# The read-out of the sample states in two jobs between the gate products, instead of in one behind them

## The diff under test

The one read-out job `GY` becomes two, `GY0` and `GY1`, each over four channel groups. On TensorE they stand behind `gate2` and `gate5`, ahead of `YT`; on ScalarE and VectorE their evacuations move to matching places among the gates, ahead of the split of the output weights. Both write the same halves of a bank pair as before, each its own columns, and each job's small products are 16 and 128. The number of jobs grows by one.

```diff
--- before.py
+++ after.py
@@ -61,8 +61,8 @@
              for i in range(TILES)]
 TILE_AT = [J_WKV + sum(map(len, TILE_JOBS[:i])) for i in range(TILES)]
 J_STO = TILE_AT[-1] + len(TILE_JOBS[-1])
-SMP_JOBS = ("s0t0", "s0t1", "s0t2", "s0t3", "Q", "M", "tV", "tBK", "bonus", "P2", "XT2", "gate0", "gate1", "gate2", "gate3",
-            "gate4", "gate5", "gate6", "gate7", "YT", "GY", "A0", "tG", "A1", "U", "YU", "smean", "A2", "A3", "svar", "SS0",
+SMP_JOBS = ("s0t0", "s0t1", "s0t2", "s0t3", "Q", "M", "tV", "tBK", "bonus", "P2", "XT2", "gate0", "gate1", "gate2", "GY0",
+            "gate3", "gate4", "gate5", "GY1", "gate6", "gate7", "YT", "A0", "tG", "A1", "U", "YU", "smean", "A2", "A3", "svar", "SS0",
             "A4", "A5", "SS1", "SS2", "A6", "A7", "SS3", "TO0", "B0", "B1", "TO1", "TO2", "B2", "B3", "TO3", "B4", "B5",
             "norm1", "B6", "B7")
 J_SMP = J_STO + 1
@@ -976,29 +976,36 @@
             wait_emptied(pe, js("P2"))
             s_dve(pe, "XT1")
             square("XT2", SM["P2"], SM["XT"])
+            def state_parts(e):
+
+                j, gs = js(f"GY{e}"), range(4 * e, 4 * e + 4)
+                wait_free(pe, j)
+                if e == 0:
+                    wait_emptied(pe, js("tV"))
+                    wait_emptied(pe, js("s0t3"))
+                for g in gs:
+                    for p in range(2):
+                        n = 2 * g + p
+                        mm = nc.tensor.matmul(bank(j, 1)[p * HD:(p + 1) * HD, g * NS:(g + 1) * NS],
+                                              SM["UV"][NS:2 * NS, n * HD:(n + 1) * HD], SM["NT"][NS:2 * NS, p, g, :],
+                                              start=True, stop=True)
+                for g in gs:
+                    for b in range(NB):
+                        for p in range(2):
+                            ch = slice(p * HD, (p + 1) * HD)
+                            out = bank(j, 0)[ch].rearrange("p (x a n) -> p x a n", x=2, a=KT)
+                            mm = nc.tensor.matmul(out[:, :, g, b * DS:(b + 1) * DS], S0T[b // 2][ch, g, b % 2, :],
+                                                  SM["AR"][ch, g, :, b * DS:(b + 1) * DS], start=True, stop=True)
+                mm.then_inc(filled, 2)
+
             for m in range(KT):
                 gate(m)
+                if m in (2, 5):
+                    state_parts(m // 3)
             pe_turn_y(pe, TILES - 1, js("YT"))
-
-            j = js("GY")
-            wait_free(pe, j)
-            wait_emptied(pe, js("tV"))
-            wait_emptied(pe, js("s0t3"))
-            for n in range(NH):
-                g, p = n // 2, n % 2
-                mm = nc.tensor.matmul(bank(j, 1)[p * HD:(p + 1) * HD, g * NS:(g + 1) * NS],
-                                      SM["UV"][NS:2 * NS, n * HD:(n + 1) * HD], SM["NT"][NS:2 * NS, p, g, :],
-                                      start=True, stop=True)
-            for g in range(KT):
-                for b in range(NB):
-                    for p in range(2):
-                        ch = slice(p * HD, (p + 1) * HD)
-                        out = bank(j, 0)[ch].rearrange("p (x a n) -> p x a n", x=2, a=KT)
-                        mm = nc.tensor.matmul(out[:, :, g, b * DS:(b + 1) * DS], S0T[b // 2][ch, g, b % 2, :],
-                                              SM["AR"][ch, g, :, b * DS:(b + 1) * DS], start=True, stop=True)
-            mm.then_inc(filled, 2)
             pe_out_unit(pe, "A0")
-            wait_emptied(pe, js("GY"))
+            wait_emptied(pe, js("GY0"))
+            wait_emptied(pe, js("GY1"))
             j = js("tG")
             pe_transposes(pe, j, [(bank(j, g // 4)[0:NS, (g % 4) * P:(g % 4 + 1) * P], SM["GT"][:, g, :])
                                   for g in range(KT)])
@@ -1464,10 +1471,21 @@
             eng.wait_ge(gate_lo, 1)
             act(GHX[32:32 + LG - P], GHL[GR, 1, :], ACT.Copy).then_inc(gate_hi, 1)
             act_centred_squares(eng, TILES - 1)
-            for m in range(4):
+            def state_part(e):
+
+                j, gs = js(f"GY{e}"), slice(4 * e, 4 * e + 4)
+                wait_filled(eng, j)
+                act(SM["GT"][:, gs], bank(j, 1)[:, 0:KT * NS].rearrange("p (a b) -> p a b", a=KT)[:, gs], ACT.Copy)\
+                    .then_inc(emptied[j % 4], 1)
+
+            for m in range(3):
                 gate(m)
             act_root_squares(eng, TILES - 1)
-            for m in range(4, KT):
+            state_part(0)
+            for m in range(3, 6):
+                gate(m)
+            state_part(1)
+            for m in range(6, KT):
                 gate(m)
             act_turned_y(eng, TILES - 1, js("YT"))
 
@@ -1478,9 +1496,6 @@
             act_wo_split(eng, 0)
             for k in range(KT):
                 high(0, k)
-            j = js("GY")
-            wait_filled(eng, j)
-            act(SM["GT"][:], bank(j, 1)[:, 0:KT * NS].rearrange("p (a b) -> p a b", a=KT), ACT.Copy).then_inc(emptied[j % 4], 1)
             act_copy_out(eng, js("tG"), rows2(SM["G"][:]), both(js("tG"))[0:NS])
             act_wo_split(eng, 1)
             j = js("U")
@@ -2163,17 +2178,27 @@
                 biased(0, k)
             dve_square_sums(eng, TILES - 1)
             dve_scale(eng, TILES - 1)
-            for k in range(KT):
+            need("DC")
+
+            def state_part(e):
+
+                j, gs = js(f"GY{e}"), slice(4 * e, 4 * e + 4)
+                wait_emptied(eng, j, 0)
+                kinds = bank(j, 0).rearrange("p (x a n) -> p x a n", x=2, a=KT)[:, :, gs]
+                nc.vector.tensor_copy(R[:, gs, tok], kinds[:, 1])
+                tt(A["GT"][:, gs], A["GT"][:, gs], kinds[:, 0], ADD).then_inc(emptied[j % 4], 1)
+
+            for k in range(3):
+                gated(0, k)
+            state_part(0)
+            for k in range(3, 6):
+                gated(0, k)
+            state_part(1)
+            for k in range(6, KT):
                 gated(0, k)
             dve_wo_split(eng, 0)
             for k in range(KT):
                 low(0, k)
-            need("DC")
-            j = js("GY")
-            wait_emptied(eng, j, 0)
-            kinds = bank(j, 0).rearrange("p (x a n) -> p x a n", x=2, a=KT)
-            nc.vector.tensor_copy(R[:, :, tok], kinds[:, 1])
-            tt(A["GT"][:], A["GT"][:], kinds[:, 0], ADD).then_inc(emptied[j % 4], 1)
 
             def decayed(q):
                 st = S0T[q][:]
@@ -2191,7 +2216,8 @@
             dve_wo_out(eng, "A0", "A1")
             dve_wo_split(eng, 1)
             wait_filled(eng, js("YU"))
-            wait_emptied(eng, js("GY"))
+            wait_emptied(eng, js("GY0"))
+            wait_emptied(eng, js("GY1"))
             tt(R[:, :, tok], R[:, :, tok], s8(js("YU")), ADD).then_inc(emptied[js("YU") % 4], 2)
             sample_mean()
             decayed(0)
```

## The computation

```python
def wkv7_scan(S0, r, decay, k, v, a_vec, b_vec):
    def step(S, inp):
        r_t, w_t, k_t, v_t, a_t, b_t = inp
        sa = jnp.einsum('bhvk,bhk->bhv', S, a_t)
        S = S * w_t[:, :, None, :] + sa[..., None] * b_t[:, :, None, :] + v_t[..., None] * k_t[:, :, None, :]
        return S, jnp.einsum('bhvk,bhk->bhv', S, r_t)
...
    g = jax.nn.sigmoid(xg @ g1) @ g2
...
    y = ((y - mu) * lax.rsqrt(var + GN_EPS)).reshape(B, T, D) * gn_w + gn_b
    y = (y + bonus.reshape(B, T, D)).astype(x.dtype)
    out = (y * g) @ w_o
```

## The kernel as it stood

| | before |
|---|---|
| median of 3 runs | 1404.22 us (1404.02 to 1405.74) |
| span of the profiled execution | 1400.3 us |
| TensorE busy | 1352.9 us (97%) |
| VectorE busy | 898.2 us (64%) |
| ScalarE busy | 659.3 us (47%) |
| chain that ended last | TensorE 91%, VectorE 4%, ScalarE 2% |

### Its profile

How to read it: one execution, slowest core, us unless ns; L and a number is a source line. 1 busy time by engine, 2 the same in 40 slices (tenths; PEclk the granted TensorE clock), 3 DMA queues, 4 the chain that set the end, 5 groups by cost and what they waited for, 6 DMA issues and landing times.

```text
span 1400.3 us, 33514 instructions
## 1 busy us (share of the span) xinstructions
PE 1352.9 (97%) x14880; PEld 1315.6 (94%) x14880; DVE 898.2 (64%) x1170; ACT 659.3 (47%) x893; POOL 29.3 (2%) x28
## 2 busy tenths in 40 slices
PE   6999998999999898999999999999999999999998
PEld 4899998988989898999999999999999999999997
DVE  6855258696976658576556667756677767555553
ACT  3533236464655545464444544434544545543443
POOL 0000002020110000000000000000000000000000
PEclk8999999999999989999999999999999999999999
DMA  4323200000041213675555544454555555546551
GB/s 129 109 92 111 76 1 4 3 3 3 3 56 37 69 62 95 187 232 188 186 181 181 172 161 151 157 167 159 168 184 165 177 169 178 168 160 185 167 165 64
DMA packets 178704, 172.41 MB, mean 123 GB/s; under 512 B 22656, under 2 KB 176584, under 8 KB 178562
## 3 DMA queue, kind: packets, MB, share of 16 engines
q1 hardware_dynamic: 178562, 170.28, 38.6%
HBM read 165.09 MB, written 5.18 MB: 122 GB/s over the span
## 4 chain that ended last, share of the span: by engine, by line
PE 91%; DVE 4%; ACT 2%; issue 1%; DMA 0%; ACTq 0%; SPq 0%; DVEq 0%
PE ps L1096 55%; PE ps L601 11%; PE ps L682 7%; PE ps L647 4%; PE ps L630 2%; PE ps L849 1%; PE ps L1121 1%; PE ps L858 1%; PE ps L695 1%; PE ps L801 1%; PE ps L997 1%; DVE wkv_P1T L2006 1%; PE ps L923 1%; PE ps L763 1%; PE ps L717 1%
## 5 line engine op out<-in xcount | busy, mean ns | idle before, releaser
L1288 ACT ACTIVATE w_hi<-w_raw 128x1024 fp32r<-128x1024 f32 x272 | 273.3, 1053 | 450.1 <-PE ps L1096 417.0
L1750 DVE TENSOR_TENSOR w_lo<-w_raw,w_hi 128x1024 fp32r<-128x1024 f32 x272 | 321.1, 1222 | 60.5 <-ACT w_hi L1288 60.2
L1096 PE MATMUL ps<-hidden_hi,w_hi 128*128 128x256 f32 (+1 forms) x1024 | 297.7, 291 | 0.1
L1096 PE MATMUL ps<-xs_hi,w_hi 128*128 128x256 f32 (+1 forms) x1024 | 296.4, 289 | 0.0
L1096 PE MATMUL ps<-hidden_lo,w_hi 128*128 128x256 f32 (+1 forms) x1024 | 295.8, 289 | 0.0
L1096 PE MATMUL ps<-xs_lo,w_hi 128*128 128x256 f32 (+1 forms) x1024 | 295.6, 289 | 0.0
L1096 PE MATMUL ps<-hidden_hi,w_lo 128*128 128x256 f32 (+1 forms) x1024 | 294.3, 287 | 0.0
L1096 PE MATMUL ps<-xs_hi,w_lo 128*128 128x256 f32 (+1 forms) x1024 | 294.2, 287 | 0.0
L1096 PEld LDWEIGHTS ps<-hidden_hi,w_hi 128*128 128x128 f32 x1024 | 193.0, 188 | 2.1 <-DVE hidden_lo L2431 1.8
L1096 PEld LDWEIGHTS ps<-hidden_lo,w_hi 128*128 128x128 f32 x1024 | 192.9, 188 | 0.3
L1096 PEld LDWEIGHTS ps<-xs_hi,w_hi 128*128 128x128 f32 x1024 | 192.8, 188 | 0.2
(11 more groups left out here) (370 smaller groups left out, 1926.4 us busy)
## 6 DMA issues: line engine op xcount, KB each, us to landing
w_raw<-in_ffn_w SPq DMA_DIRECT2D x128, 1024.0 KB, 5.2
w_raw<-in_rwkv_w_rkv SPq DMA_DIRECT2D x12, 1024.0 KB, 5.4
w_raw<-in_rwkv_w_o SPq DMA_DIRECT2D x8, 1024.0 KB, 5.0
x_rows<-in_x_prompt SPq DMA_DIRECT2D x4, 512.0 KB, 5.3
smp_state_rows<-in_state_wkv SPq DMA_DIRECT2D x8, 256.0 KB
out_wkv_sample<-smp_state_out SPq DMA_DIRECT2D x8, 256.0 KB
out_y_prompt<-y_rows SPq DMA_DIRECT2D x4, 512.0 KB
pool_w_whole<-in_pool_w SPq DMA_DIRECT2D x1, 1024.0 KB, 7.8
```

The costliest lines, as they stand in the source:

```text
L1096: mm = nc.tensor.matmul(bank(j, m)[:, 0:w], wt[:, k, m * P:(m + 1) * P], xt, start=(k == 0 and wt is wh and xt is xh), stop=(k == KT - 1 a ...
L1288: act(WHI[b][:, 4 * e:4 * e + 4], RAW[u % 2][:, 4 * e:4 * e + 4], ACT.Copy).then_inc(whi_half, 1)
L1750: tt(WLO[b][:, ks], RAW[u % 2][:, ks], WHI[b][:, ks].bitcast(F32), SUB).then_inc(wlo_half, 1)
```

## A guess before measuring

TensorE alone was taken to bound the changed stretch. 3.5 us saved in the read-out against 4.8 us idle, with A0's clock open, gave 0.6 us gained to 1.7 us lost; forecast 1405.0 us, range 1402.3 to 1407.6.

## Measured

Run time went up by 0.51%.

| | before | after |
|---|---|---|
| median of 5 runs each, side by side | 1405.03 us (1404.02 to 1405.74) | 1412.29 us (1410.10 to 1413.12) |
| ratio, 95% interval | | 1.0051 (1.0039 to 1.0063) |
| span of the profiled execution | 1400.3 us | 1409.0 us |
| TensorE busy | 1352.9 us | 1356.3 us |
| first gate product to the end of A0 | 482.59 to 510.45, 27.9 us | 482.11 to 519.38, 37.3 us |

A forecast was written before the change was run, and what follows sets the result against it.

The forecast's parts named there:

- The lost cover: Ahead of A0: with the read-out moved before the turning, TensorE waits idle 4.8 us for the copy and splits.
- I expect the clock to stay up. That is 3.5 us saved: In the read-out: two jobs of some 4 us between dense gate products keep the granted clock up, saving 3.5 us.
- The full-clock price of the read-out, 7.5 to 8.2 us,: Whole read-out on TensorE at full clock, at 25 to 28 ns per small product, against 11.55 us before.
- A0 starts slow after the stand: Output unit A0, after 4.8 us of TensorE idle, likely starts at low clock; it ends between 509.9 and 512.1 us.
- The extra evacuations cost nothing: On ScalarE and VectorE: the added evacuations of the second job fall on engines with room.
- The strongest way slower, about 1408 us,: On TensorE: the clock falls inside both jobs too and the gate products behind them run slow; slower given 0.15.
- the prediction's own sum for A0's end: End of A0 between 509.9 us (full clock) and 512.1 us (half), against 510.45 us before.

## Afterwards

### Why the prediction was wrong

Measured was a loss of 7.3 us (1412.29 against 1405.03 us); forecast was no change, 1405.0 us within 1402.3 to 1407.6 us. **The main cause is that the read-out used to cover the preparation of output unit A0 and no longer does: TensorE stands idle for 5.0 us ahead of A0, and no gain of the clock pays for it.** The preparation hangs on the turning of the last y tile: ScalarE copies the turned tile, then makes the high parts, VectorE the low parts. With the read-out moved ahead of the turning, TensorE stands idle for 5.02 us between the turning and A0. Taking away that wait, by making the splits earlier on ScalarE and VectorE with TensorE's order untouched, brought the kernel from 1412.29 to 1404.87 us. Putting in the wait without a job between the gates, by moving the read-out whole ahead of the turning, made 1411.33 us, where the kernel before took 1405.24 us.

Point by point:

- *The lost cover.* The prediction saw it and sized it at 4.8 us of idle time. Measured were 5.02 us in the changed kernel and 5.00 us with the read-out moved in one piece. This step was right.
- *"I expect the clock to stay up. That is 3.5 us saved".* This step failed, and with it the balance: the 3.5 us were to pay for most of the idle time. The two jobs took 0.58 + 4.89 and 0.58 + 5.23 us, 11.28 us in all, where the one job had 11.55 us and 7.5 to 8.2 us were forecast; the granted clock fell in both and was 0.50 in the stretch behind the first. The five gates behind the jobs ran mostly at the low level and took 9.01 us, against 5.15 us in the kernel before; the sum had no term for them. With the wait taken away, the interleaved order took 1.0005 (0.9992 to 1.0018) of the time before. That interval allows 1.1 us of gain or 2.5 us of loss, not the 3.5 us.
- *The full-clock price of the read-out, 7.5 to 8.2 us,* was somewhat low as well. With the two jobs put behind the turning, one of them ran wholly at full clock and took 0.58 + 3.83 us, so both would take 8.8 us, and even a clock that stayed up would have saved 2.7 us.
- *A0 starts slow after the stand.* Right: the forecast left A0 between 2.9 us (full clock) and 5.1 us (half). It took 4.43 us behind the stand of 5.02 us and 5.14 us behind that of 5.00 us. In the changed kernel the clock was back at 1.00 in the turning, ahead of the stand, and it was at 0.50 when A0 began behind it, at 514.95 us. Against the 4.69 us of the kernel before that is no loss, but with the splits made earlier, with no stand, A0 took 3.05 us at full clock. So the stand costs 5.0 us of idle time and 1.4 us in A0 (4.43 less 3.05), 6.4 us. The difference of the two ratios gives (1.0051 - 1.0005) x 1405 = 6.5 us, and their intervals leave some 2.5 us either way.
- *The extra evacuations cost nothing.* Right as far as the runs can tell: two jobs behind the turning took 1404.87 us, 0.9995 (0.9984 to 1.0005) of the time before.
- *The strongest way slower, about 1408 us,* had the clock fall inside both jobs and the gates behind them run slow. The trace shows just that, but the price was too small: without the 3.5 us the prediction's own sum for A0's end, from 0.6 us gained to 1.7 us lost, becomes 2.9 to 5.2 us lost, and the slow gates come on top.

In the profiled executions A0 ended 9.4 us later, counted from the first gate product: 5.0 us of stand, 4.7 us ahead of it, less 0.3 us in A0. The timed runs lost 7.3 us, so some of the 4.7 us is scatter; 1.0 us of it lies in the first three gates (5.50 against 4.46 us), which come ahead of both jobs. The slow gates behind the jobs are not the luck of one execution: with the splits made earlier they took 8.65 us, against 9.01 us. But there the low clock had only moved, out of the read-out (10.04 us for both jobs, against 11.55 us) and out of A0 (3.05 us, against 4.69 us) into the gates, and the time was that of the kernel before within the interval. In the changed kernel the stand took back what A0 would have gained. How much of the remaining 0.7 us (the ratio of 1.0005) is the interleaving and how much is scatter stays open.

The Trainium skill, page "TensorE: Matmul & The Clock Gate", section "Architectural detail: the array is 16× 32×32, not 1× 128×128", says that ScalarE and VectorE take their instructions in strict order. The trace agrees: in the kernel after, ScalarE waited 1.40 us for the turning, and the weight split behind it, which needs nothing of the turned tile, started only at 510.95 us. Placed earlier in ScalarE's order it started at 498.93 us, under the second read-out job.

### What to carry to other kernels

Before a piece of work is moved on the busiest engine, ask what the other engines do during it. Here 11.5 us of small products were also the cover of 4.8 us of copies and splits, and the cover was worth more than the place. When the work must move, move what it covers with it: the same order on TensorE cost nothing that the runs could tell (1.0005 of the time before, 0.9992 to 1.0018) once the splits stood earlier in the order of ScalarE and VectorE. A hope that the clock will stay up should not stand in a sum as a credit unless some stretch of the trace shows that very mix of work at full clock.

### What the runs showed of the hardware

The clock falls under work. In the stretch from 500 to 504 us of the kernel after, the records have TensorE busy for all of the 4.00 us, with 92 instructions that are all 64x64 products with 8 columns, and the granted clock is 0.61; in the kernel before, 79 of them in 4.00 us ran at 0.50. The Trainium skill, page "TensorE: Matmul & The Clock Gate", section "What's actually happening", says that the clock is set "based on how busy the PE has been recently". By the records' busy time alone the trace does not agree; short products in an unbroken row were followed by the low level just as the stand ahead of A0 was. The fall can also come behind the products: with the splits made earlier the first job ran at full clock (3.83 us), and the dense gate products turned slow 0.8 us after its end.

Where the clock falls also differs from execution to execution. The first read-out job behind the third gate took 4.89, 3.83 and 4.41 us in three kernels that are alike on TensorE up to there, and the times of the kernel before go from 1402.16 to 1410.22 us over 29 runs. The mean granted clock of those runs goes with their time: 0.985 in the run of 1402.16 us, 0.979 in that of 1410.22 us. The same section of the Trainium skill says that the moment of the change varies since the hardware's count does not start anew with the kernel; the scatter agrees with that, though no run here shows why the moment varies.
